# Norms two slots ahead, packed transposes with copies behind them, compact bias tables and paired transposes of P in an encoder block on 8 cores

## The diff under test

In the first pass the norm of a block stands two slots ahead of its use, one `nrm` behind each `glu`; there are four `xn` and three `hT`, and ACT's squares go to a buffer of their own (`junkA`). The DVE transpose (L521 now) writes a packed buffer `ut`, and a copy behind it puts the elements into `u32`, by ACT for even steps and by POOL for odd ones. w_ada comes uncast in eight pieces from SP's queue and DVE casts it (L485). POOL's zeros for `W` move from the start to the thirteenth norm. In the second pass the bias table holds only the 320 nearest keys of each head, less the value that all far keys have (softmax is the same), and one row of zeros and mask shared by the heads; with 640 keys one instruction reads both through a stride, with 384 or 512 keys it is two instructions. Two heads share a `P` and one transposing DMA (1280 columns), with three `P`, four `PT`, and `LAG` 8. `attn` has two buffers. The convolution steps are laid out over the slots anew, and `ap` of the second half is done by DVE (L896).

```diff
-LAG = 6
-NSC, NP, NPT, NV = 2, 3, 5, 10
+LAG = 8
+NSC, NP, NPT, NV = 2, 3, 4, 10
...
+    order = [("nrm", s, i) for s in range(2) for i in range(4)] + [("mod", 0, 0)]
+    for s in range(NS):
         for c in range(4):
-            if s + 1 < NS and c == 2:
-                order.append(("glu", s, 2))
+            order.append(("glu", s, c))
+            if s + 2 < NS:
+                order.append(("nrm", s + 2, c))
+            if s + 1 < NS and c == 1:
                 order.append(("mod", s + 1, 0))
-                continue
-            order.append(("glu", s, c))
-            if s + 1 < NS and c < 2:
-                order += [("nrm", s + 1, 2 * c), ("nrm", s + 1, 2 * c + 1)]
     return order
 
 
...
+    bn = [[("bn", p, k) for k in range(8)] for p in range(2)]
+    ap = [[("ap", p, k) for k in range(8)] for p in range(2)]
+    si = [[("si", p, k) for k in range(16)] for p in range(2)]
+    conv = {0: [("wb", 0, 0), ("wb", 0, 1)] + cv(0, 0, 7),
+            1: cv(0, 7, 16),
+            2: bn[0] + [("lnm", 0, 0), ("lnv", 0, 0)] + ap[0][:2],
+            3: ap[0][2:] + si[0][:8],
+            4: si[0][8:] + cv(1, 0, 5),
+            5: cv(1, 5, 14),
+            6: cv(1, 14, 16) + bn[1] + [("lnm", 1, 0), ("lnv", 1, 0)],
+            7: ap[1] + si[1][:8],
+            8: si[1][8:]}
...
+            def reorder(u, way, eng):
+
+                if u < 0 or u % 2 != way:
+                    return
+                eng.wait_ge(*ut_dve.at(u))
+                args = dict(out=u32[:, u % 4, :, 1 + 16 * (u // 4):17 + 16 * (u // 4)],
+                            in_=ut[u % 4][:].rearrange("p b c -> p c b"))
+                if way:
+                    eng.tensor_copy(**args).then_inc(*u_pool.tick(u))
+                else:
+                    eng.activation(func=AF.Identity, **args).then_inc(*u_act.tick(u))
 
...
+                        if n == 12:
+
+                            pool.wait_ge(*ada_mm.at(0))
+                            for i in range(2):
+                                pool.memset(W[i].rearrange("p g t n -> p (g t n)"), 0.0)
...
-                                               in_=win_v[:, :, i * 512:(i + 1) * 512]).then_inc(*l_qkv[i].tick(0))
+                                               in_=win_v[:, :, i * 512:(i + 1) * 512]).then_inc(*l_qkv.tick(i))
+                    if k == "glu":
+                        reorder(n - 1, 1, pool)
+                reorder(NB - 1, 1, pool)
+
 
                 pool.wait_ge(*l_nb.at(0))
-                flat = nbias[:].rearrange("p h k -> p (h k)")
-                pool.tensor_scalar(out=flat, in0=flat, scalar1=-1.0, scalar2=None, op0=ALU.mult).then_inc(
-                    *nb_pool.tick(0))
+                pool.wait_ge(*l_far.at(0))
+                pool.tensor_scalar(out=nbias[:, 0, :], in0=nbias[:, 0, :], scalar1=-1.0, scalar2=None, op0=ALU.mult)
+                for h in range(8):
+                    o = pool.tensor_scalar(out=nbias[:, 1 + h, :], in0=nbias[:, 1 + h, :], scalar1=farb[:, h:h + 1],
+                                           scalar2=-1.0, op0=ALU.subtract, op1=ALU.mult)
...
-                        if n >= 3:
-                            act.wait_ge(*a_tr[(n - 3) % 4].at(n - 3))
-                        act.activation(out=xn[n % 3][:], in_=xa[n % 4][:], func=AF.Square,
+                        if n:
+                            act.wait_ge(*a_sq.at(n - 1))
+                        act.activation(out=junkA[:], in_=xa[n % 4][:], func=AF.Square,
                                        accum_out=ast[:, n:n + 1]).then_inc(*a_sq.tick(n))
...
                         n = 4 * s + i
+                        if n < 4:
+                            for h in (2 * n, 2 * n + 1):
+                                dve.wait_ge(*l_wada[n].at(2 * n + 1))
+                                dve.tensor_copy(out=wab[h], in_=waf[h % 6]).then_inc(*wab_dve.tick(h))
...
                             dve.wait_ge(*ut_dve.at(u - 2))
+                        if u >= 4:
+                            dve.wait_ge(*(u_pool if u % 2 else u_act).at(u - 4))
...
                         dve.wait_ge(*u_dve.at(u))
-                        dve.transpose(out=u32[:, i, :, 1 + 16 * s:17 + 16 * s].rearrange("p c b -> p b c"),
+                        dve.transpose(out=ut[u % 4][:],
...
+                        if b % 2 == 0:
+                            continue
+                        m, w = 4 * a + b // 2, sum(span(a))
+                        sp.wait_ge(*P_act.at(2 * m + 1))
+                        if m >= NPT:
+                            sp.wait_ge(*pv_pe.at(2 * (m - NPT) + 1))
+                        sp.dma_start_transpose(out=PT[m % NPT][:, 0:2 * w // 128, :],
+                                               in_=P[m % NP][:, 0:2 * w]).then_inc(*P_tr[m % NPT].tick(m))
                     elif k == "at" and b == 1:
...
+                        m, w = n // 2, n1 + n2
+                        if b % 2 == 0 and m >= NP:
+                            act.wait_ge(*P_tr[(m - NP) % NPT].at(m - NP))
+                        act.activation(out=P[m % NP][:, (b % 2) * w:(b % 2 + 1) * w], in_=sc[n % NSC][:, 0:n1 + n2], func=AF.Exp,
                                        scale=-1.0, bias=mn[:, b:b + 1]).then_inc(*P_act.tick(n))
...
+                    elif k == "ap" and a == 1:
+                        if b == 0:
+                            dve.wait_ge(*lnv_pool.at(a))
+                        for i in range(8 * b, 8 * b + 8):
+                            o = dve.tensor_scalar(out=y32[:, i, :], in0=y32[:, i, :], scalar1=ln[:, 3, i:i + 1],
+                                                  scalar2=ln[:, 2, i:i + 1], op0=ALU.subtract, op1=ALU.mult)
+                        o.then_inc(*ap_dve.tick(b))
...
+                            dve.tensor_tensor_reduce(out=dst[:, 0:w - 320], in0=src[:, 0:w - 320],
+                                                     in1=nbias[:, 0, 64:w - 256], op0=ALU.add, op1=ALU.min, scale=1.0,
+                                                     scalar=first, accum_out=low).then_inc(*S_low.tick(n))
+                            dve.wait_ge(*S_low.at(n))
+                            src, dst, first, w = src[:, w - 320:w], dst[:, w - 320:w], low, 320
+                        if w == 640:
+                            src, dst = (t.rearrange("p (a k) -> p a k", a=2) for t in (src, dst))
+                            table = nbias[:, 0:b + 2:b + 1, :]
+                        else:
+                            table = nbias[:, b + 1, 320 - w:320]
+                        dve.tensor_tensor_reduce(out=dst, in0=src, in1=table, op0=ALU.add, op1=ALU.min, scale=1.0,
+                                                 scalar=first, accum_out=low).then_inc(*S_dve.tick(n))
                     elif k == "at":
                         pv = psum[:, 1024 + b * 512:1024 + b * 512 + 260].rearrange("p (h d) -> p h d", d=65)
                         dve.wait_ge(*pv_pe.at(8 * a + 4 * b + 3))
                         dve.reciprocal(out=rc[:, 4 * b:4 * b + 4], in_=pv[:, :, 64]).then_inc(*rc_dve.tick(a, b))
                         dve.wait_ge(*rc_dve.at(a, b))
```

160 lines of the change are left out of this document (80 added, 80 removed).

## The computation

```python
def token_mixer(h, ...):
    z = h @ w_in + b_in                       # 1024 -> q,k,v (512 each), glu_a, glu_b (512 each), two gates (1024 each)
    q, k, v, glu_a, glu_b, gate_a, gate_b = jnp.split(z, splits, axis=-1)
    a = chunked_rel_attention(q, k, v, rel_bias) @ w_attn_o
    u = glu_a * jax.nn.sigmoid(glu_b)
    u = causal_dwconv(u, w_dw, b_dw)          # 31 taps
    u = jax.nn.silu(layer_norm(u, g_ln, b_ln))
    cb = u @ w_conv_o + b_conv_o
    return (jax.nn.sigmoid(gate_a) * a + jax.nn.sigmoid(gate_b) * cb) @ w_mix_o

def reference(x, c, ...):                     # x (8, 4096, 1024), c (8, 1024)
    mod = jax.nn.silu(c) @ w_ada + b_ada      # six vectors of 1024
    h = rms_norm(x, g_pre_mix) * (1.0 + sc_m) + sh_m
    x = x + gt_m * rms_norm(token_mixer(h, ...), g_post_mix)
    h = rms_norm(x, g_pre_ffn) * (1.0 + sc_f) + sh_f
    return x + gt_f * rms_norm(conv_ffn(h, ...), g_post_ffn)
```

## The kernel as it stood

| | us |
|---|---|
| runs of the kernel before | 2515.25 median of 3 (2512.03 to 2645.52) |
| the profiled execution, its own time | 2511.34 |
| its span on the slowest core (core 4) | 2509.5 |
| spans of the eight cores | 2492.1 to 2509.5 |
| PE busy | 1940.4 |
| DVE, ACT, POOL busy | 1454.7, 1032.5, 474.6 |

### Its profile

The page is one execution under the profiler, slowest core; times in us unless marked ns, Lnnn a source line. Parts: engine busy times, 40 slices in busy tenths (PEclk is TensorE's granted clock), DMA queues, the critical chain, the costliest instruction groups (busy, mean ns, idle before and its releaser), DMA issues.

```text
span 2509.5 us, 35022 instructions; the slowest of 8 cores (2492.1 to 2509.5 us)
## 1 busy us (share of the span) xinstructions
PE 1940.4 (77%) x10359; PEld 873.3 (35%) x10548; DVE 1454.7 (58%) x2712; ACT 1032.5 (41%) x1876; POOL 474.6 (19%) x622
## 2 busy tenths in 40 slices
PE   0555577737775462899999798898989898989898
PEld 0222233312432121344444343343434343434343
DVE  2456725727555373344444368586767676767674
ACT  1222256525762352233333245353535353535342
POOL 3000265391550820011110000000000000000000
PEclk9877788867997765999999899999999999999999
DMA  9675126636677358879999875121212121212111
GB/s 198 137 205 148 50 95 117 132 50 132 136 136 127 61 110 144 183 164 173 173 174 134 223 235 174 47 72 47 72 44 71 42 73 46 69 49 68 46 48 51
DMA packets 368425, 279.68 MB, mean 111 GB/s; under 512 B 298736, under 2 KB 326768, under 8 KB 364784
## 3 DMA queue, kind: packets, MB, share of 16 engines
q1 hardware_dynamic: 296032, 217.14, 32.9%
q0 software_dynamic: 72208, 60.30, 16.4%
HBM read 210.26 MB, written 67.63 MB: 111 GB/s over the span
## 4 chain that ended last, share of the span: by engine, by line
PE 41%; DVE 7%; issue 5%; DMA 4%; ACT 2%; POOL 1%; SPq 0%; DVEq 0%; ACTq 0%; POOLq 0%
PE ps_all L1276 13%; PE ps_all L1295 12%; PE ps_all L1211 8%; PE ps_all L1242 3%; PE ps_all L1226 2%; PE ps_all L1229 2%; DMA x1s<-sb_xbuf 2%; DVE sb_acc L1481 2%; DVE sb_acc L1476 1%; DVE sb_gbuf L1382 1%; DVE sb_GP L1481 1%; DMA sb_xbuf<-x 1%; POOL sb_nst L1171 1%; ACT sb_crep L1339 1%; DMA sb_h2T<-sb_crep 0%
## 5 line engine op out<-in xcount | busy, mean ns | idle before, releaser
L773 ACT ACTIVATE sb_P<-sb_sc,sb_mn 128x640 bf16<-128x640 f32 (+4 forms) x256 | 200.0, 792 | 217.4 <-DMA sb_PT<-sb_P 140.4
L863 DVE CUSTOM_DVE_ANT_0 sb_sc<-ps_all,sb_nbias 128x640 f32<-128x640 f32 (+4 forms) x256 | 196.2, 776 | 132.9 <-ACT sb_P L773 77.2
L1211 PE MATMUL ps_all<-sb_hC,sb_R 128*128 128x512 bf16 x1002 | 232.7, 382 | 13.9 <-DMA sb_hC<-hTs 12.7
L423 PE MATMUL ps_all<-sb_hT,sb_wglu 128*128 128x512 bf16 x501 | 129.2, 422 | 132.2 <-DVE sb_hT L465 131.3
L1276 PE MATMUL ps_all<-sb_h2T,sb_R 128*128 128x512 bf16 x753 | 177.1, 392 | 38.3 <-DVE sb_acc L1481 26.7
L721 PE MATMUL ps_all<-sb_KT,sb_QT 64*128 64x512 bf16 (+3 forms) x224 | 76.4, 341 | 155.2 <-DVE sb_mn L863 154.6
L1276 PE MATMUL ps_all<-sb_xbuf,sb_R 128*128 128x512 bf16 x753 | 173.5, 387 | 27.9 <-DVE sb_acc L1481 17.9
L1295 PE MATMUL ps_all<-sb_R,sb_gbuf 128*128 128x512 bf16 x799 | 188.0, 379 | 0.9
L1357 ACT ACTIVATE sb_acc<-ps_all,sb_colv 128x512 f32<-128x512 f32 x236 | 182.5, 774 | 0.3
L1476 DVE SCALAR_TENSOR_TENSOR sb_acc<-ps_all,sb_colv,sb_acc 128x511 f32<-128x511 f32 x236 | 167.5, 742 | 11.3 <-ACT sb_acc L1357 9.9
L683 PE MATMUL ps_all<-sb_hB,sb_wqkv 128*128 128x512 bf16 x477 | 139.9, 444 | 39.9 <-DMA sb_hB<-hTs 11.8
(11 more groups left out here) (162 smaller groups left out, 3421.7 us busy)
## 6 DMA issues: line engine op xcount, KB each, us to landing
sb_rbuf<-x1s SPq DMA_DIRECT2D x64, 512.0 KB, 3.4
sb_xa<-x SPq DMA_DIRECT2D x32, 512.0 KB, 5.5
sb_xbuf<-x SPq DMA_DIRECT2D x32, 512.0 KB, 5.8
x1s<-sb_xbuf SPq DMA_DIRECT2D x32, 512.0 KB, 7.7
out<-sb_rbuf SPq DMA_DIRECT2D x32, 512.0 KB, 2.7
sb_R<-w_ada POOLq DMA_DIRECT2D x12, 1024.0 KB, 21.0
wupb<-w_up POOLq DMA_DIRECT2D x16, 704.0 KB, 11.6
hTs<-sb_hT SPq DMA_DIRECT2D x8, 1024.0 KB, 4.8
```

Of the source, the lines that this page charges most:

```text
L423: mm = pe.matmul(bank(2 * (u % 3) + half), lhsT=wglu[:, dc, half * 512 + i * 128:half * 512 + (i + 1) * 128], rhs=hT[s % 2][:, dc, :], sta ...
L773: act.activation(out=P[n % NP][:, 0:n1 + n2], in_=sc[n % NSC][:, 0:n1 + n2], func=AF.Exp, scale=-1.0, bias=mn[:, b:b + 1]).then_inc(*P_act ...
L863: dve.tensor_tensor_reduce(out=sc[n % NSC][:, 0:n1 + n2], in0=region(n, a), in1=nbias[:, b, 640 - n1 - n2:640], op0=ALU.add, op1=ALU.min, ...
L1211: mm = pe.matmul(bank(2 * (n % 2) + half), lhsT=wg[:, dc, half * D + b * 128:half * D + (b + 1) * 128], rhs=hC[a % 2][:, dc, :], start=(dc ...
```

## Timing with the edit

Run time went down by 6.3%.

| | before | after |
|---|---|---|
| runs | 2512.0, 2515.3, 2645.5, 2720.7 us | 2353.9, 2355.1, 2357.2, 2357.3 us |
| profiled execution, its span | 2511.3, 2509.5 us | 2355.1, 2353.5 us |

The ratio is 0.937, with a 95% interval of 0.935 to 0.940; it rests on the two shorter runs of before, since in the two longer ones the cores of one die or both ran at a lower clock. The prediction was 2340, the measured median is 2356.2.

The account below looks back on a forecast made before the run. It took waits between engines, not a busy engine, to bound the first and second pass. Terms of -88 us and -87 us brought 2511.3 to 2336, and 3.9 for the runs' median gave 2340; range 2280 to 2420.

Parts of the forecast that it names:

- Start: First pass, before PE's first matmul with GLU weights: PE starts at 65 us, between 55 and 76; before 68.64.
- a bound of 76: First pass, upper limit of PE's start in us, if norms 0 to 3 wait behind w_ada.
- Slots: First pass, PE's eight slots: 16.5 us each, 132 in all, plus 15 us of load stall in slots 0 and 1.
- The copies: First pass, 16 reordering copies on ACT and 16 on POOL: zero on the path, range 0 to 40 us.
- rival C: First pass: each of 16 POOL copies holds DVE by the port for 0.8 to 3.1 us, +32, total 2372; chance 0.12.
- End: First pass, after PE: POOL's sign change about 8 us plus last DVE and copy steps 4, so 12 us.
- Second pass: Slots t = 0 to 8 of the second pass, changes summed slot by slot: -87 us, to 605 us.
- The stall left in t = 3: Second pass: POOL's 60.3 us before the first `silu`, 35 covered by heads; 26 us of DVE's 35.3 us stall stays.
- the rate of the ring: Second pass, buffers of P between ACT and the transposes: pairs allow one head per about 1.1 us instead of 1.7.
- Rival D: Second pass: pairs bring nothing, PE at a low clock is the limit; gain -45 instead of -87, total 2395; chance 0.10.
- Rival E: Second pass: reduction with a table read in two pieces takes 1.64 us instead of 0.82, total 2545; chance 0.03.
- Rival B: First pass: transposes stay late, or the packed one costs 2.4 us as before; pass 270, total 2385; chance 0.15.

Follow-up runs that it names:

- e2: Changed kernel with w_ada loaded and cast by four DMAs of POOL's queue, as before the change, without casts on DVE: PE start 61.1 us, run 2346.0 us, ratio 0.932.
- e7: Changed kernel with all 32 reordering copies on ACT and none on POOL: first pass 228.7 us, run 2347.2 us, ratio 0.934.
- e3: Changed kernel with POOL's nine sign changes of nbias done one at a time behind the last nine slots' GLU steps: run 2345.6 us, ratio 0.932.
- e4: Changed kernel with P transposed one head at a time, 5 PT buffers and LAG 6: second pass 668.6 us, run 2420.7 us, ratio 0.961.

## Looking back

### Why the prediction held, and where it missed

**Start: missed by 15 us.** The step took 65 and a bound of 76; PE started at 80.3 (78.3 on the median core). It priced w_ada's casts as "12 us beside DMA time" and went by the bytes. Norms that wait behind w_ada were its bound of 76, and it didn't take them: DVE does norm 0 behind a pair of casts that waits for 2 MB of fp32. What it left out altogether is SP's queue, where `x` loads stand between those of w_ada. e2 takes both out and gets 61.1.

**Slots: the size right, partly by luck.** 132 us of matmuls and 15 of stall were forecast, 149.1 measured, with a wait of 15.76 us in slot 2. But PE was busy for only 119.3 of them, since the forecast took 16.5 us a slot from the first product of before, which stood behind a wait of 23.07 us. Here the products behind a wait of 5.70 us or more took 16.0 to 16.3 us, and those behind one of about 2 us took 13.97 (at 98.15 and 146.06). PE waited for the other 29.8: 14 us of waits beside that of slot 2, which the forecast put at nothing, filled what the matmuls gave back. So one of its signs failed too: PE's idle time behind `hT` was to fall under 30 us and is 45.3, 16.1 of them ahead of the first product. DVE's 12.8 us a slot had been worked out with norm steps of 0.75; they took 1.38 on average, the one beside the memset counted in, yet DVE stayed under PE's pace (95.2 us busy of 149.1). The packed transpose, 0.712 us, was sized from a row with another type and a strided read, but a packed write as here.

**The copies: zero on the path, nearly.** 3 us in the slots by e7, in which ACT took over the copies, and rival C's +32 is out. Its mechanism is there:

```profile
103.07 1.04 POOL L372 COPY sb_R<-sb_ut 128x512 bf16<-128x512 bf16 x1
...
111.85 6.95 POOL L393 MEMSET sb_R<- 128x4096 bf16 x2
```

```profile
100.22 0.75 DVE L492 TENSOR_SCALAR sb_xn<-sb_xa,sb_ast 128x1024 bf16<-128x1024 f32 x1 [0.87 <-POOL sb_ast L271]
...
103.29 1.37 DVE L492 TENSOR_SCALAR sb_xn<-sb_xa,sb_ast 128x1024 bf16<-128x1024 f32 x1 [0.86 <-POOL sb_ast L271]
...
112.07 7.88 DVE L492 TENSOR_SCALAR sb_xn<-sb_xa,sb_ast 128x1024 bf16<-128x1024 f32 x1 [0.86 <-POOL sb_ast L271]
```

These are POOL's and DVE's timelines of after in slot 1. A norm step alone takes 0.75 us, beside a copy of 1.04 it takes 1.37, beside two memsets of 6.95 together (and a third of 0.65) it takes 7.88; both held steps end 0.55 us behind POOL's last instruction. The Trainium skill has this as exclusion for a whole instruction, of a DVE instruction in a two-port mode and one of GpSimd ("SBUF — State Buffer", "Who interferes with whom"), and the trace agrees. The copies' hold is 0.6 us a step here, where C gave 0.8 to 3.1, and DVE had room for it. The hold by the memset cost PE nothing in slot 2: `mod` there waited 1.32 us longer, for its transpose.

**End: missed by 5.5 us.** 12 forecast, 17.5 measured. The nine sign changes take 11.75 us and not 8: scaled from 13.16 us for 5120 columns they should take 0.82 us each, and an instruction with a column as operand takes 1.34. Another 1.4 us pass before POOL's next issue. e3 shows the whole term was avoidable.

**Second pass: -84.5 for -87 forecast, and the slots close.** Forecast and measured: t0 +13, +15; t1 +2, +8; t2 -20, -17; t3 -22, -20; t4 -6, -3.5; t5 -3, -8; t6 -17, -16; t7 -26, -29; t8 -8, -12. The stall left in t = 3 was 26 forecast, 29.2 measured; `ap` on DVE 0.2 us forecast, 0.267 measured; the landing of a transpose of 1280 columns 3.5 us forecast and 3.5 measured.

By cause the picture is coarser. Undone one at a time, the pairs are worth 62 us (41 room, 21 number), the table 16, `ap` on DVE 16: 94 us, where the pass gained 86. The prediction gave the pairs the rate of the ring, 1.7 us a head against 1.1, which counts both the room and the number; it didn't say that the room does more. Nor do these rates follow from its rows: an exponential of 0.82 us and a landing of 2.6 over three buffers are 1.1 us a head before, and two of 0.82 and a landing of 3.5 over six heads are 0.9. No term of the -87 is worked out from them. Rival D is out by e4. The 8 us too many may be in part the second instructions of the compact tables (the 16 heads with 384 and 512 keys take DVE 13.4 us and 1.3 of reading minimums, where they took 9.8: 5 us, in t = 1) or an overlap of the parts; the tables, the second `attn` buffer and `LAG` weren't tried alone, and this stays open. Rival E is out: 0.818 us before and after.

**Rival B** had two roots. The strided price didn't apply (0.712 us). Late transposes did show, in slot 2 alone, and for the 15 us that the forecast had for them.

The profiled execution missed 2336 by 19 us: the first pass is 23 too long (start 15, slots 2, end 5.5) and the second 2.5, and the third gave back 5.9, on this core alone. The runs missed by 16, since their median stands 1.1 us above that execution and not the 3.9 that was added.

### What to carry to other kernels

Ask of each instruction that an edit puts on an engine not only how long it takes but what it waits for, and what stands behind it in that queue: the casts with their loads (17 us at PE's start) and the sign changes (12 us) cost what they did by their place in a queue: in e2 and e3, where they don't stand there, that time is gone. When a ring between two engines is replaced by one of pairs, room and number change together; test each before crediting one, and read the answer on the median core, since one late load can make the slowest core tell another story. A lead of one more slot, which needed a third `hT` buffer and a fourth `xn`, did more here than making the slowest instruction 3.4 times faster.

### What was not expected of the hardware

An issue of a plain load from SP's queue, about 0.5 us when the queue is idle, took 14.71 us behind two 1 MB loads of w_ada, with the loads of the GLU weights under way from POOL's queue, so that SP's queue is itself a thing to wait for. A transpose of `xn` beside loads took 7 to 10.5 us to issue (8.86 and 10.54 above; from 1.78 for the first to 9.53 in e2).
